# Norms between long products: tile by tile, with a modulation unit between the two tiles in one of them

## The edit

`norm_part` gives the chunks and tokens of group g. In norms 1 to 4 a group is now four chunks of one tile: groups 0 and 1 are tile 0's eight chunks, groups 2 and 3 tile 1's. PE waits for the diagonal of the tile at hand alone. DVE empties a group in four instructions of 128 columns; before, it took two of 256. The first product waits for three low parts ahead of chunks 0 to 3 and for all four ahead of chunks 4 to 7. In norm 1 the second unit of the modulation ada1b is moved from ahead of the norm to between groups 1 and 2 on PE, and its reading on DVE to behind the first subtraction. In norms 2 and 3 the modulation units stay where they were. Norm 0 computes as before.

```diff
@@ -135,6 +135,13 @@
         return wpack[h0 + j + (8 if name == "ple" else 0)]
     part = slice(j % 2 * HALF // 2, (j % 2 + 1) * HALF // 2)
     return wpack[h:h + step + 1:step, :, part].rearrange("h p n -> p h n")
+
+
+def norm_part(n, g):
+
+    if n == 0:
+        return slice(2 * g, 2 * g + 2), slice(0, TOK)
+    return slice(4 * (g % 2), 4 * (g % 2) + 4), slice(g // 2 * P, (g // 2 + 1) * P)
 
 
 def bcast(ap, axis, n):
@@ -527,13 +534,13 @@
                 for half in range(2):
                     split_one(name, unit, half)
 
-            def x_high(name):
+            def x_high(norm):
 
                 for g in range(4):
-                    n = TURN0[name] + g
+                    n = TURN0[f"norm{norm}"] + g
                     act.wait_ge(t_free[n % 2], n // 2 + 1)
-                    nc.scalar.activation(hTh[:, 2 * g:2 * g + 2, :], hT[:, 2 * g:2 * g + 2, :],
-                                         ACT.Copy).then_inc(sem("x_high"), 1)
+                    c, tok = norm_part(norm, g)
+                    nc.scalar.activation(hTh[:, c, tok], hT[:, c, tok], ACT.Copy).then_inc(sem("x_high"), 1)
 
             def mixed_high(name):
 
@@ -558,7 +565,7 @@
                         nc.scalar.activation(std[:, t:t + 1], ss[:, t:t + 1], ACT.Sqrt, bias=epsc,
                                              scale=1.0 / D).then_inc(sem(("norm_std0", "norm_std")[t]), 1)
                     split_one(FIRST[n], 0, 0)
-                    x_high(f"norm{n}")
+                    x_high(n)
                     split_one(FIRST[n], 0, 1)
                     return
                 for t in range(TT):
@@ -888,9 +895,9 @@
 
                 return product(G[:, b % 2, 0, half * 256:(half + 1) * 256], lambda k: xT[:, k, :], lambda k: w[:, k, :])
 
-            def modulation_columns(name):
-
-                for i in range(dict(UNITS)[name]):
+            def modulation_columns(name, units=(0, 1, 2, 3)):
+
+                for i in units[0:dict(UNITS)[name]]:
                     b, h = BLOCK0[name] + i, 2 * (UNIT0[name] + i)
                     block_free(b)
                     for half in range(2):
@@ -947,7 +954,8 @@
 
             def x_split(name):
 
-                return lambda g: pe.wait_ge(sem("x_low"), 4 * X_SPLIT.index(name) + g + 1)
+                have = (1, 2, 3, 4) if name == "norm0" else (3, 3, 4, 4)
+                return lambda g: pe.wait_ge(sem("x_low"), 4 * X_SPLIT.index(name) + have[g])
 
             def mixed_split(name):
 
@@ -990,14 +998,17 @@
             def scaled(t, c):
                 return lambda dst: nc.tensor.matmul(dst, xs[:, t, c * P:(c + 1) * P], xdiag[:, t, :], start=True, stop=True)
 
-            def norm(n):
+            def norm(n, between=None):
                 if n == 0:
                     pe.wait_ge(sem("norm_xhat"), 2)
                     turn_stream("norm0", ybuf)
                     return
-                pe.wait_ge(sem("x_diag"), 2 * n)
                 for g in range(4):
-                    turn(f"norm{n}", g, [scaled(t, c) for c in (2 * g, 2 * g + 1) for t in range(TT)])
+                    t = g // 2
+                    if g == 2 and between:
+                        modulation_columns(*between)
+                    pe.wait_ge(sem("x_diag"), 2 * n - 1 + t)
+                    turn(f"norm{n}", g, [scaled(t, 4 * (g % 2) + c) for c in range(4)])
 
             def spare(name, i=0):
                 n = SPARE0[name] + i
@@ -1093,7 +1104,7 @@
             pe.wait_ge(sem("mixed_a"), 2)
             turn_stream("mix_a", ybuf)
             simple(wide, hT, "a_out", ready=mixed_split("mix_a"))
-            modulation_columns("ada1b")
+            modulation_columns("ada1b", (0,))
 
             def ffn(f):
                 simple(rows, hT, f"up{f}", 2, ready=x_split(f"norm{2 * f + 1}"))
@@ -1109,7 +1120,7 @@
                     long_sum(f"down{f}", nb, lambda t, k: fhT[:, k, t * P:(t + 1) * P],
                              lambda t, k: flT[:, k, t * P:(t + 1) * P], lambda s: pe.wait_ge(sem("f_low"), 8 * f + s + 1))
 
-            norm(1)
+            norm(1, ("ada1b", (1,)))
             ffn(0)
             simple(modulation, cB, "ada1c", 1)
 
@@ -1446,16 +1457,18 @@
                 for half in range(2):
                     split_one(name, unit, half)
 
-            def x_parts(name, evac):
+            def x_parts(name, evac, between=None):
 
                 for g in range(5):
                     if g < 4:
                         evac(g)
                     if g > 0:
-                        c = slice(2 * g - 2, 2 * g)
+                        c, tok = norm_part(X_SPLIT.index(name), g - 1)
                         dve.wait_ge(sem("x_high"), 4 * X_SPLIT.index(name) + g)
-                        V.tensor_tensor(hTl[:, c, :], hT[:, c, :], hTh[:, c, :].bitcast(F32),
+                        V.tensor_tensor(hTl[:, c, tok], hT[:, c, tok], hTh[:, c, tok].bitcast(F32),
                                         ALU.subtract).then_inc(sem("x_low"), 1)
+                    if g == 1 and between:
+                        between()
 
             def turned_in(name):
                 for g in range(4):
@@ -1527,32 +1540,38 @@
                             V.reciprocal(rstd[:, 1:2], std[:, 1:2]).then_inc(sem("norm_rstd"), 1)
                             dve.wait_ge(sem("norm_rstd"), n + 1)
                         V.tensor_scalar(xdiag[:, t, :], ident, rstd[:, t:t + 1], None, ALU.mult).then_inc(sem("x_diag"), 1)
-                        if filler and filler != "ada1c":
+                        if filler == "ada1f" or filler == "ada1b" and t == 0:
                             pick_columns(filler, t)
-                        elif filler and t == 1:
+                        elif filler == "ada1c" and t == 1:
                             modulations(filler, (0,))
-                    if filler and filler != "ada1c":
+                    if filler == "ada1f":
                         bias_columns(filler)
                     made[0] += 1
 
+                between = (lambda: pick_columns(filler, 1)) if filler == "ada1b" else None
+
                 def evac(g):
                     p = turn_done(f"norm{n}", g)
-                    for c in (2 * g, 2 * g + 1):
-                        src = T[:, p, (c % 2) * TOK:(c % 2 + 1) * TOK]
+                    chunks, tok = norm_part(n if n < 5 else 0, g)
+                    width = tok.stop - tok.start
+                    for i, c in enumerate(range(chunks.start, chunks.stop)):
+                        src = T[:, p, i * width:(i + 1) * width]
                         if n < 4:
-                            ins = V.tensor_scalar(hT[:, c, :], src, scol[:, n, c:c + 1],
+                            ins = V.tensor_scalar(hT[:, c, tok], src, scol[:, n, c:c + 1],
                                                   mcol[:, n // 2, 2 * (n % 2), c:c + 1], ALU.mult, ALU.add)
                         else:
-                            ins = V.tensor_scalar(hT[:, c, :], src, ncols[:, n, c:c + 1], None, ALU.mult)
+                            ins = V.tensor_scalar(hT[:, c, tok], src, ncols[:, n, c:c + 1], None, ALU.mult)
                     ins.then_inc(t_free[p], 1)
 
                 if n < 5:
-                    x_parts(f"norm{n}", evac)
+                    x_parts(f"norm{n}", evac, between)
                     if n == 0:
                         split_one(FIRST[n], 0, 0)
                     split_one(FIRST[n], 0, 1)
                     if filler == "ada1c":
                         modulations(filler, (1,))
+                    elif filler == "ada1b":
+                        bias_columns(filler)
                 else:
                     for g in range(4):
                         evac(g)
```

## The computation

```python
def rmsnorm(x, g):
    xf = x.astype(jnp.float32)
    y = xf * lax.rsqrt(jnp.mean(xf * xf, axis=-1, keepdims=True) + EPS) * g.astype(jnp.float32)
    return y.astype(x.dtype)
...
        x = x + g1 * rmsnorm(y, norm_g[i, 1])
        h = rmsnorm(x, norm_g[i, 2]) * (1.0 + sc2) + sh2
        y = jnp.square(jax.nn.relu(h @ ffn_w1[i])) @ ffn_w2[i]
        x = x + g2 * rmsnorm(y, norm_g[i, 3])
```

## Where the time went without the edit

| | us |
|---|---|
| median of 3 runs | 1907.02 |
| lowest, highest | 1901.23, 1907.56 |
| profiled execution, own time | 1896.83 |
| profiled execution, span | 1893.5 |
| PE busy in the span | 1588.0 (84%) |
| DVE busy | 1065.6 (56%) |
| POOL busy | 523.5 (28%) |
| ACT busy | 509.5 (27%) |

### One profiled run, no edit

How to read it: one execution, slowest core, us unless ns; L and a number is a source line. 1 busy time by engine, 2 the same in 40 slices (tenths; PEclk the granted TensorE clock), 3 DMA queues, 4 the chain that set the end, 5 groups by cost and what they waited for, 6 DMA issues and landing times.

```text
span 1893.5 us, 19950 instructions
## 1 busy us (share of the span) xinstructions
PE 1588.0 (84%) x7959; PEld 1123.7 (59%) x7959; DVE 1065.6 (56%) x1822; ACT 509.5 (27%) x683; POOL 523.5 (28%) x559
## 2 busy tenths in 40 slices
PE   3997689999998899989998887777677768887776
PEld 3876589889977799879775577422222223432224
DVE  2352666546456655444876468656564756565443
ACT  2340244434423345333322211211111112112101
POOL 2000000001000000010000035466666666666662
PEclk7998899999999999989999988799999988899999
DMA  9348555557565555644331459899999999999994
GB/s 360 135 154 302 213 220 179 183 195 277 179 218 189 205 179 181 195 173 140 134 111 63 148 188 420 347 385 347 369 379 380 349 367 371 374 366 370 382 375 182
DMA packets 114885, 486.78 MB, mean 257 GB/s; under 512 B 12152, under 2 KB 12320, under 8 KB 98544
## 3 DMA queue, kind: packets, MB, share of 16 engines
q0 software_dynamic: 77200, 282.18, 38.8%
q1 hardware_dynamic: 37600, 203.44, 30.5%
HBM read 484.51 MB, written 1.06 MB: 256 GB/s over the span
## 4 chain that ended last, share of the span: by engine, by line
PE 55%; DVE 13%; POOL 13%; DMA 9%; issue 8%; another core or an unknown queue 2%; ACT 1%; SPq 0%; POOLq 0%; DVEq 0%; ACTq 0%
PE G L866 19%; PE G L876 19%; POOL late L496 6%; PE M L1348 6%; POOL mod L496 3%; DMA ring<-in_wpack 3%; DMA late<-in_peer_v,mod 2%; POOL arena L496 2%; PE T L866 2%; PE G L1264 2%; POOL ybuf L496 1%; DMA mod<-in_peer_v,mod 1%; DVE late L2124 1%; DMA ybuf<-in_peer_v,mod 1%
## 5 line engine op out<-in xcount | busy, mean ns | idle before, releaser
L1436 DVE TENSOR_TENSOR wlo<-ring,whi 128x2048 fp32r<-128x2048 f32 x116 | 265.7, 2292 | 285.8 <-ACT whi L518 285.6
L518 ACT ACTIVATE whi<-ring 128x2048 fp32r<-128x2048 f32 x120 | 229.2, 1911 | 334.0 <-PE G L876 167.1
L1348 PE MATMUL M<-late,cB 128*128 128x512 f32 x480 | 238.0, 628 | 62.2 <-DMA late<-in_peer_v,mod 46.1
L2124 DVE SCALAR_TENSOR_TENSOR late<-late,G 128x1024 f32<-128x1024 f32 x128 | 154.1, 1219 | 119.7 <-DMA late<-in_peer_u,mod 99.9
L1348 PEld LDWEIGHTS M<-late,cB 128*128 128x128 f32 x480 | 86.4, 194 | 210.6 <-DMA late<-in_peer_v,mod 114.8
L805 ACT ACTIVATE cB<-consts,mod 128x128 f32<-128x128 f32 x240 | 87.4, 396 | 435.8 <-PE M L1348 194.1
L1348 PE MATMUL M<-mod,cB 128*128 128x512 f32 x240 | 122.2, 639 | 59.3 <-issue 29.9
L496 POOL DMA_INDIRECT late<-in_peer_v,mod x128 | 121.7, 951 | 66.4 <-issue 33.8
L496 POOL DMA_INDIRECT late<-in_peer_u,mod x128 | 121.5, 949 | 42.0 <-issue 36.6
L1348 PEld LDWEIGHTS M<-mod,cB 128*128 128x128 f32 x240 | 44.0, 199 | 134.6 <-issue 74.4
L866 PE MATMUL G<-hTh,whi 128*128 128x256 f32 x760 | 107.7, 285 | 0.0
(11 more groups left out here) (383 smaller groups left out, 2576.7 us busy)
## 6 DMA issues: line engine op xcount, KB each, us to landing
ring<-in_wpack SPq DMA_DIRECT2D x192, 1024.0 KB
mod<-in_ada_b POOLq DMA_DIRECT2D x4, 512.0 KB, 9.4
arena<-in_norm_g POOLq DMA_DIRECT2D x4, 512.0 KB, 7.5
late<-in_peer_u,mod POOLq DMA_INDIRECT x128
late<-in_peer_v,mod POOLq DMA_INDIRECT x128
xs<-in_x SPq DMA_DIRECT2D x1, 1024.0 KB, 13.1
arena<-in_wsT POOLq DMA_DIRECT2D x1, 1024.0 KB, 7.7
mod<-in_bs POOLq DMA_DIRECT2D x1, 1024.0 KB, 12.1
```

What stands on the lines that cost most here:

```text
L518: nc.scalar.activation(whi[:, q % 2, :], ring[:, raw % RING, :], ACT.Copy).then_inc(hi_done, 1)
L1348: ins = nc.tensor.matmul(M[:, nb, :], diags[:, k % DIAGS, :], rowbufs[g % GBUF][:, nb, :], start=(n == 0), stop=(n == NSEL - 1))
L1436: V.tensor_tensor(wlo[:, q % 2, :], ring[:, raw % RING, :], whi[:, q % 2, :].bitcast(F32), ALU.subtract).then_inc(raw_free[raw % RING], 1)
L2124: V.scalar_tensor_tensor(out=row, in0=row, scalar=1.0, in1=G[:, t, :, :], op0=ALU.mult, op1=ALU.mult, accum_out=dots[:, t, n:n + 1]).then_ ...
```

## Timing with the edit

New time over old: 1.0058, so slower.

The changed kernel took 1914.77 us at the median against 1903.75 us for the kernel before in the same comparison. The ratio is 1.0058, with a 95% interval of 1.0041 to 1.0076, that is 11.0 us slower, with bounds of 7.8 and 14.5 us. Two slow executions of the changed kernel (2307 us at a mean granted clock of 0.641, and 1930.36 us at 0.934) are left out of the ratio.

What follows compares the result with a forecast made beforehand. The prediction took DVE's activation work, its first subtraction held by POOL's, to end last behind a norm. Delays of about 4, 1.6, 3 and 1.9 us summed to 10.5 us; it forecast 1917 us, range 1906 to 1923.

Steps and rivals of the forecast that it cites:

- the four terms: Norms 1 to 4: the product behind each ends or starts later, about 4, 1.6, 3 and 1.9 us, sum 10.5 us.
- The earlier start: Tile 0's earlier transposes in norms 1 to 4: they fill time in which DVE is held anyway, about 0 us.
- the gathered wait: Product behind norms 1 to 4: starts only after the third subtraction, which ends about 3.9 us after POOL's hold on DVE.
- Narrower emptyings: DVE in norms 1 to 4: 128 columns take 0.33 us against 0.48 for 256; a group costs 1.3, not 0.95.
- norm 4's: Product behind norm 4: about 1.9 us later, with its matmuls at full clock.
- Norm 1's term: Product behind norm 1: starts at 260.1, its 24 matmuls ended at 260.2 before, so about 4 us later.
- The moved modulation unit: Norm 1 on DVE: the moved modulation reading delays the third subtraction by another 0.6 us.
- Nothing is won back: Behind norms 1 and 3: PE is busy without a gap, so none of the delay is recovered.
- The other side, 1902 us: Rival: first subtraction follows late transposes, not POOL; 1.5 us earlier start counts in norms 1, 3, 4. Faster by over 0.5%: 0.08.

## Looking back

### Why the prediction was right

The forecast was 1917 us, 10 us above the 1907.02 us it started from, by four norms that each end later; 11.0 us were measured (1914.77 against 1903.75). The main cause is that the product behind a norm now waits for three of the four subtractions: this wait alone, put into the kernel before, lengthened the four norms by 9.6 us, of the 13.5 us by which the change lengthened them. In its terms the forecast added up to 10.5 us. That this lies closer to the 11.0 us of the medians than to the 13.5 us of the norms is luck, since two of the four terms were too small. It gave 0.50 to a loss of over 0.5% and 0.42 to a smaller difference; the measured 0.58%, with bounds of 0.41 and 0.76, doesn't decide between them.

- **The earlier start is worth nothing: right.** The prediction said that the first subtraction of the activations is held by POOL's subtraction of weights, whatever comes sooner ahead of it. The emptyings of norm 1 began 1.4 us sooner, and the first subtraction ended 13.85 us behind the product ahead, against 13.82 us before; in the other three norms the distance also moved by 0.1 us at most. With POOL's instruction moved to DVE in the kernel before, the same subtraction took 0.69 us instead of 4.22. POOL is not the only hold: the prediction also said that ACT copies the weight ahead of the activations, and in norm 1 that copy, waiting for the weight's transfer, started 6.80 us behind the product ahead against 6.77 before, so the copy of the activations gained 0.2 us and not 1.4. The Trainium skill, page "SBUF — State Buffer", section "SBUF: two separate sides", says that a VectorE operation with two SBUF inputs and a GpSimd operation that reads SBUF exclude each other for a whole instruction. This case's traces agree: 4.59 us beside POOL in the changed kernel, with the end 0.55 us behind POOL's, and 0.69 us without.

- **The main cause: the gathered wait of the product. Right.** A product that streams over all 256 tokens needs chunk 0 of both tiles. In the tile order that is ready only with the third of four subtractions; in the old order it was ready with the first, and the product's 24 matmuls ran in DVE's shadow between the later ones. With these waits alone in the kernel before, the four norms were 9.6 us longer, of the 13.5, and the time 11.7 us (1914.69 against 1902.99).

- **Narrower emptyings: right in size.** The estimate of 0.33 us for an emptying of 128 columns came out at 1.36 / 4 = 0.34, so a group costs 1.36 us where it cost 0.98. With the narrow emptyings alone in the kernel before, the four norms were 4.0 us longer. With both edits in the old order they took 88.87 us, in the changed kernel 89.72, in the kernel before 76.23: what the norms lost is these two.

- **Per norm.** The forecast for norms 1 to 4 was about +4, +1.6, +3 and +1.9 us; measured +5.08, +1.71, +3.28 and +3.42, 13.5 and not 10.5. The term furthest off is norm 4's. The prediction had its matmuls at full clock, as in the kernel before. Now PE waits 4.97 us for the third subtraction, and the first eight pairs run at the lower clock: the 24 took 4.60 us, where norm 2's took 3.11, and this is the 1.5 us that the term lacked. Norm 1's term is 1.1 us short for a like reason: the sum left about 4 us for its 24 matmuls, and they took 5.46 us, all at the lower clock. Their start was forecast at 260.1 and came at 260.64, in an execution that was 0.45 us late already. The old end that the prediction set against it, 260.2, is 260.52 in the chain of the kernel before.

- **The moved modulation unit: right.** It was put down with the 0.6 us of its reading on DVE; putting it back in the changed kernel took 0.61 us off norm 1.

- **Nothing is won back: right.** The prediction said that the long products behind norms 1 and 3 have no gap that could take up a delay. Behind norm 1 the 744 matmuls took 89.41 us, against 89.28 before, and behind norm 3 89.56 against 89.27, without a gap.

- **The other side, 1902 us,** rested on the subtraction following the transposes and not POOL. With POOL's subtraction moved to DVE in both kernels the tile order was still 10.5 us slower at the median (1912.75 against 1902.28), so that road was closed even without POOL's hold.

What stays open: with the narrow emptyings alone the kernel before was 11.7 us slower at the median (interval of the ratio 1.0046 to 1.0098), as much as with the waits alone, and only 4.0 us of it stand in the four norms. Where the rest stands isn't shown, and the two losses in time don't add up to that of the changed kernel (11.0 us). That the wait is the larger part is therefore shown for the norms' own time and not for the device time.

### What to carry to other kernels

Before reordering a producer so that its first half is ready sooner, ask what the consumer needs first: if it takes both halves of one piece at a time, order by halves makes it wait for nearly all of the work. Then look for the wait that ends last on the shortened path. Here it was another engine's instruction, and everything sooner ahead of it only made that wait longer. Splitting instructions to fit the new order has a price of its own, here 0.34 us for 128 columns against 0.48 for 256.

### What the runs showed of the hardware

A wait of a few microseconds on PE costs more than itself. In the changed kernel PE was idle for 4.97 us ahead of norm 4's product, and the timeline shows the first eight pairs of its matmuls at 0.58 to 0.72 us and the last four at 0.40:

```profile
860.16 0.72 PE L928 MATMUL G<-hTh,whi 128*128 128x256 f32 x2 [4.97 <-DVE hTl L1468]
860.68 0.63 PE L928 MATMUL G<-hTl,whi 128*128 128x256 f32 x2
...
863.24 0.58 PE L928 MATMUL G<-hTl,whi 128*128 128x256 f32 x2
863.65 0.40 PE L928 MATMUL G<-hTh,wlo 128*128 128x256 f32 x2
```

The granted clock over norm 1's stretch was 0.91 of full speed before and 0.79 with the change, over norm 3's 0.83 and 0.72. In the table of stretches (busy times of the engines, then clock, DMA share and GB/s) the first two rows are of the kernel before, the next three of the changed kernel:

```profile
242.00:260.00 18.00, 11.99 (x181) 10.86 (x170) 15.82 (x27) 10.23 (x18) 4.51 (x1) 0.91 0.76 294
635.00:655.00 20.00, 13.83 (x187) 12.53 (x185) 16.95 (x28) 10.89 (x18) 4.51 (x1) 0.83 0.67 264
...
242.00:266.00 24.00, 13.41 (x187) 12.49 (x186) 20.06 (x36) 10.67 (x18) 4.51 (x1) 0.79 0.60 222
445.00:467.00 22.00, 20.45 (x119) 18.20 (x118) 18.36 (x32) 10.45 (x18) 6.72 (x5) 1.00 0.75 273
642.00:665.00 23.00, 14.21 (x185) 13.08 (x178) 19.57 (x36) 10.72 (x18) 4.51 (x1) 0.72 0.62 233
```

Norm 2, where a modulation unit keeps PE at work up to shortly before the product, stays at the upper level (2.4 GHz, 1.00), and its loss is the smallest of the four. Over the whole of norm 4's stretch the clock did not fall (0.70 over 834 to 851 us before, 0.76 over 844 to 865 us after): before, the lower clock lay ahead of the product (0.58 over 834 to 846 us), whose pairs then took 0.40 to 0.50 us.

POOL's hold took only DVE's subtraction, which reads SBUF twice. The emptyings, which read PSUM, were not held: in norm 4 of the changed kernel four of them began at 852.78 us and took 1.12 us in the middle of POOL's 4.53 us instruction, against 1.11 us for the four that ran after it.
